# A two-layer hybrid decoder step with expert retrieval: modulation split over the first unit, first norm's shift and scale as columns, fewer mask loads, a trimmed inverse, second norm's rows in the score buffer

## The diff under test

- Four pieces of layer 0's modulation (shift and scale of the first norm) run ahead; the other twenty run at twenty seams of the first unit, among them the seven half seams of the inverse and conv0, which had none.
- For the first four pieces of each layer the result is also transposed on TensorE into modT, columns per channel. The first norm no longer applies shift and scale; they are applied where the transposed h leaves PSUM: on ScalarE with per-partition scale and bias for prompt tiles, on VectorE for the batch tile. mod_a is no longer loaded.
- The ring W alternates slots through all units, holds weights only (and the batch tile's state and cache), and is one chunk deeper at the places where mod_a and mod_b stood. The second norm's rows and the gate go to J, the score buffer, after the attention has been read out of it.
- The masks are loaded in full for the first and the batch tile of a layer, one 128-column part for the second tile, and nothing for the third and fourth.
- Level 0 of the inverse uses transposes of BT in place of two groups of matmuls with identity; the last level no longer updates X; the copies of the identity into X and XT are gone.

```diff
-CHUNKS = ["mod_a", "conv0", "conv1", "conv2", "swq", "z", "misc", "state", "cache",
-          "wo0", "wo1", "mod_b", "wq0", "wq1", "wq2", "wq3"]
+CHUNKS = ["conv0", "conv1", "conv2", "swq", "z", "misc", "state", "cache",
+          "wo0", "wo1", "wq0", "wq1", "wq2", "wq3"]
...
-MOD_SEAMS = dict(swq=1, z=1, misc=1, qkv=1, decay=1, kk=1, state=1, scores=1, softmax=1, pv=1, conv2=1, hswq=1)
-assert sum(MOD_SEAMS.values()) == MB
+FIRST = 4
+MOD_SEAMS = dict(swq=1, z=1, misc=1, qkv=1, decay=1, kk=1, **{f"half{i}": 1 for i in range(LEVELS)},
+                 state=1, scores=1, softmax=1, pv=1, conv0=1, conv2=1, hswq=1)
+assert sum(MOD_SEAMS.values()) == L * MB - FIRST
+MASKS = 2 * P + 2 * P + LEVELS * P + 1 + NB
+
+
+def chunks(u):
+    return [c for c in CHUNKS if u % UNITS == TILES or c not in ("state", "cache")]
+
+
+SIDE = [sum(len(chunks(v)) for v in range(u)) % 2 for u in range(L * UNITS)]
...
-            for _ in rows(0):
+            spare = rows()
+            for _ in range(FIRST):
+                next(spare)
...
-                sp.dma_start(masks[:], ins["masks"][tile]).then_inc(s["masks_in"], 16)
-                last = ["before0", "before1"]
-                for c in CHUNKS:
-                    i = CHUNKS.index(c) % 2
-                    if c in ("state", "cache") and not batch:
-                        continue
+                if tile == 0 or batch:
+                    sp.dma_start(masks[:], ins["masks"][tile]).then_inc(masks_in, 16)
+                elif tile == 1:
+                    sp.dma_start(masks[:, 2 * P:3 * P], ins["masks"][tile, :, 2 * P:3 * P]).then_inc(masks_in, 16)
+                    ...
...
+                        wait("mix_sb", 1)
+                        settle()
+                        sp.dma_start(g1, mod_rows(layer, batch, 2 * D, D)).then_inc(w_in["gate1"], 16)
+                        sp.dma_start(J[:, 0, 0:2 * D], mod_rows(layer, batch, 3 * D, 2 * D)).then_inc(w_in["norm2"], 16)
...
+                    if last[at] is not None:
+                        if last[at][1] == "state":
+                            sp.wait_ge(s_stored, 16 * (layer + 1))
+                        else:
+                            waiter(sp, last[at][0])(*freed[last[at][1]])
+                        settle()
+                    last[at] = (u, c)
...
-                for i in range(2):
-                    wait("hT_ps", i + 1)
-                    A.copy(hT[:, 4 * i:4 * i + 4, :], four(B[i])).then_inc(s["hT_sb"], 1)
+                if not batch:
+                    for i in range(2):
+                        wait("hT_ps", i + 1)
+                        for k in range(4 * i, 4 * i + 4):
+                            last = A.activation(hT[:, k, :], four(B[i])[:, k - 4 * i, :], ACT.Identity,
+                                                bias=modT[:, layer, k, 0:1], scale=modT[:, layer, KC + k, 0:1])
+                        last.then_inc(s["hT_sb"], 1)
...
-                    wait("u1_ps", i + 1)
-                    A.copy(U1[:], h3(B[0][:])).then_inc(s["u1_sb"], 1)
+                    if i:
+                        wait("u1_ps", i)
+                        A.copy(U1[:], h3(B[0][:])).then_inc(s["u1_sb"], 1)
...
+                for n in range(L * MB):
+                    if n:
+                        store(n - 1)
+                    if n and n + 2 < L * MB:
+                        act.wait_ge(mod_ps, n)
+                        if n >= 2:
+                            act.wait_ge(mod_out[n % 2], 16 * (n // 2))
+                            act.wait_ge(modT_sb, min(FIRST, n - 1) if n <= MB else FIRST + min(FIRST, max(n - 1 - MB, 0)))
+                        load(n + 2)
...
+                    if j < FIRST:
+                        dve.wait_ge(modT_ps, FIRST * l + j + 1)
+                        V.tensor_copy(modT[:, l, 4 * j:4 * j + 4, :], ACC[n % 2][:, 0:36].rearrange("p (k c) -> p k c", c=9)).then_inc(modT_sb, 1)
...
-                last = V.scalar_tensor_tensor(out, src, rs, gain, ALU.mult, ALU.mult)
-                if shift is not None:
-                    link(last)
-                    last = V.tensor_tensor(out, out, shift, ALU.add)
-                return last
+                if gain is None:
+                    return V.tensor_scalar(out, src, rs, None, ALU.mult)
+                link(V.scalar_tensor_tensor(out, src, rs, gain, ALU.mult, ALU.mult))
+                return V.tensor_tensor(out, out, shift, ALU.add)
...
-                dve.wait_ge(w_in["mod_a"], 16 * (u + 1))
-                norm(wait, 1, x[:], h[:], A1, sh1).then_inc(s["h_normed"], 1)
+                norm(wait, 1, x[:], h[:], None, None).then_inc(s["h_normed"], 1)
+                if batch:
+                    for i in range(2):
+                        wait("hT_ps", i + 1)
+                        k = slice(4 * i, 4 * i + 4)
+                        shift, gain = (modT[:, layer, n + 4 * i:n + 4 * i + 4, 1:9] for n in (0, KC))
+                        out = hT[:, k, :].rearrange("p k (b t) -> p k b t", b=NB)
+                        full = [P, 4, NB, SLOTS]
+                        link(V.tensor_tensor(out, B[i][:].rearrange("p (k b t) -> p k b t", k=4, b=NB),
+                                             gain.unsqueeze(3).to_broadcast(full), ALU.mult))
+                        V.tensor_tensor(out, out, shift.unsqueeze(3).to_broadcast(full), ALU.add).then_inc(s["hT_sb"], 1)
...
-                V.tensor_copy(X, again(ident[:], H))
-                V.tensor_copy(XT, again(ident[:], H))
...
+                wait("level_b", 1)
+                V.tensor_tensor(XT, again(ident[:], H), BT[:], ALU.subtract)
                 for i in range(LEVELS):
                     yield f"half{i}"
                     wait("xu_ps", i + 1)
-                    V.tensor_tensor(X, X, h3(B[2][:]), ALU.subtract)
-                    V.tensor_tensor(XT, XT, h3(B[3][:]), ALU.subtract).then_inc(s["x_level"], 1)
+                    if i == 0:
+                        last = V.tensor_tensor(X, again(ident[:], H), h3(B[2][:]), ALU.subtract)
+                    else:
+                        if i + 1 < LEVELS:
+                            V.tensor_tensor(X, X, h3(B[2][:]), ALU.subtract)
+                        last = V.tensor_tensor(XT, XT, h3(B[3][:]), ALU.subtract)
+                    last.then_inc(s["x_level"], 1)
...
+                dve.wait_ge(w_in["norm2"], 16 * (u + 1))
...
+                    if j < FIRST:
+                        pe.wait_ge(mod_sb, n + 1)
+                        for q in range(4):
+                            last = T.transpose(ACC[n % 2][:, 9 * q:9 * q + 9], modrow[n % 4][:, P * q:P * q + P], ident[0:9, 0:9])
+                        last.then_inc(modT_ps, 1)
...
+                    if i == 0:
+                        turn(lambda j: BT[:, j, :], B[2:3], "xu_ps", none)
+                        yield "half0"
+                        yield "level0"
+                        continue
+                    wait("x_level", i)
                     for hh in range(H):
                         last = T.matmul(B[0][:, P * hh:P * hh + P], BT[:, hh, :], X[:, hh, :], start=True, stop=True)
                     last.then_inc(s["u1_ps"], 1)
                     yield f"half{i}"
-                    wait("u1_sb", i + 1)
+                    wait("u1_sb", i)
                     for hh in range(H):
-                        T.matmul(B[2][:, P * hh:P * hh + P], XT[:, hh, :], U1[:, hh, :], start=True, stop=True)
+                        if i + 1 < LEVELS:
```

More of the change, by code:

```diff
@@ L59 @@
 PER_UNIT = dict(
-    x_in=16, masks_in=16, x_mid=16, x_stored=16, xp_in=32, h_normed=1, hT_ps=2, hT_sb=2, conv_ps=3, uT_sb=1, swq_ps=1, swq_sb=1,
+    x_in=16, x_mid=16, x_stored=16, xp_in=32, h_normed=1, hT_ps=2, hT_sb=2, conv_ps=3, uT_sb=1, swq_ps=1, swq_sb=1,
     z_ps=1, z_sb=1, misc_ps=1, misc_sb=1, conv_sum=1, conv_silu=1, tail_kept=1, dt_in=1, gb_act=1,
     qkv_ps=3, qkv_sb=3, qk_normed=1, qkT_ps=2, qkT_sb=2, grow=1, g_ps=1, gcol_sb=1, diff_sb=1,
-    decay_sb=1, kk_ps=1, at_sb=1, level_b=LEVELS, u1_ps=LEVELS, u1_sb=LEVELS, xu_ps=LEVELS,
+    decay_sb=1, kk_ps=1, at_sb=1, level_b=LEVELS, u1_ps=LEVELS - 1, u1_sb=LEVELS - 1, xu_ps=LEVELS,
     x_level=LEVELS, ks_ps=1, rhs_sb=1, u_ps=1, u_sb=1, o_ps=1, dn_done=1,
@@ L67 @@
     keys_sb=4, square_sb=4, root_sb=4, top_sub=1, top_exp=1, topk_sb=1, acc_ps=1, x_out=1)
-AHEAD = dict(x_mid=16, x_stored=16, wq_ps=2)
+AHEAD = dict(x_mid=16, x_stored=16)
 HEAD = ["norm1", "conv0", "conv1", "conv2", "hswq", "hz", "hmisc"]
@@ L159, in trunk @@
         sel = sb("sel", [P, P])
-        masks = sb("masks", [P, 2 * P + 2 * P + LEVELS * P + 1 + NB])
+        masks = sb("masks", [P, MASKS])
+        modT = sb("modT", [P, L, 2 * KC, 9])
         iota = sb("iota", [P, TOPK])
@@ L190, in trunk @@
         s = {n: sem(n) for n in PER_UNIT}
-        w_in = {c: sem("in_" + c) for c in CHUNKS + ["keys"]}
+        w_in = {c: sem("in_" + c) for c in CHUNKS + ["keys", "norm2", "gate1"]}
```

(139 more changed lines are left out.)

## What the kernel has to compute

```python
mod = silu(c) @ w_ada + b_ada                     # 9 rows of c, 6 x 1024 columns
sh1, sc1, g1, sh2, sc2, g2 = split(mod, 6)
h = rmsnorm(x, norm1_g) * (1 + sc1) + sh1
proj = h @ w_in
o_dn = deltanet(proj, ...)                        # conv, then a triangular solve per head
o_sw = sliding_window_attention(proj, ...)
x = x + g1 * (concat([o_dn, o_sw]) @ w_out)
h2 = rmsnorm(x, norm2_g) * (1 + sc2) + sh2
s = einsum('thpd,hpnd->thpn', h2 @ wq, sub_keys)  # top 16 x 16 -> 16 experts per head, 8 heads
a = gelu(einsum('td,tkd->tk', h2, u_tab[idx])) * gate
x = x + g2 * einsum('tk,tkd->td', a, v_tab[idx])  # 128 expert rows of each table per token
```

## Baseline

| what | before |
| --- | --- |
| median of three runs | 4345.22 us |
| profiled execution, its own time | 4338.44 us |
| its span in the trace | 4336.6 us |
| busy: TensorE / VectorE / GpSimd / ScalarE | 84% / 62% / 54% / 24% |
| DMA moved | 1527.72 MB, mean 352 GB/s |
| granted TensorE clock, mean | 0.932 of full speed |

### One profiled run, no edit

How to read it: one execution, slowest core, us unless ns; L and a number is a source line. 1 busy time by engine, 2 the same in 40 slices (tenths; PEclk the granted TensorE clock), 3 DMA queues, 4 the chain that set the end, 5 groups by cost and what they waited for, 6 DMA issues and landing times.

```text
span 4336.6 us, 45555 instructions
## 1 busy us (share of the span) xinstructions
PE 3660.1 (84%) x15180; PEld 2168.1 (50%) x15180; DVE 2698.8 (62%) x6307; ACT 1034.7 (24%) x2478; POOL 2348.3 (54%) x2218
## 2 busy tenths in 40 slices
PE   7778789888888888879888888888888888899766
PEld 1546356544644555656456444644564455456522
DVE  1234674876776586538667666776587657664575
ACT  0111322232132222112321322132213121312122
POOL 0000475477467547434764577467647764674455
PEclk9888899999999999889999999999999998998989
DMA  7626799999999999699999999999999999997988
GB/s 272 256 100 224 285 389 406 376 375 399 395 363 384 379 382 347 250 322 377 378 356 384 348 394 391 414 375 405 393 414 381 387 389 366 377 364 298 331 327 341
DMA packets 362538, 1527.72 MB, mean 352 GB/s; under 512 B 44952, under 2 KB 46872, under 8 KB 340512
## 3 DMA queue, kind: packets, MB, share of 16 engines
q0 software_dynamic: 316480, 1151.48, 69.7%
q1 hardware_dynamic: 39632, 316.42, 18.6%
q10 hardware_dynamic: 6192, 56.91, 3.5%
HBM read 1505.45 MB, written 21.22 MB: 352 GB/s over the span
## 4 chain that ended last, share of the span: by engine, by line
PE 48%; DVE 21%; DMA 14%; issue 7%; POOL 6%; ACT 4%; SPq 0%; DVEq 0%; POOLq 0%; ACTq 0%
PE ACC L1387 20%; DVE ubuf L1133 6%; PE B L1191 6%; DMA vbuf<-in_peer_v,idxs 5%; PE B L1367 4%; DMA ubuf<-in_peer_u,idxs 4%; PE ACC L1159 3%; DMA W<-in_w_big 3%; PE B L1354 3%; POOL ubuf L526 3%; POOL vbuf L535 3%; PE B L1198 2%; PE B L1222 1%; PE B L1169 1%; DVE qkvT L854 1%
## 5 line engine op out<-in xcount | busy, mean ns | idle before, releaser
L1387 PE MATMUL ACC<-vbuf,diag 128*128 128x512 f32 x4352 | 2092.6, 629 | 381.4 <-ACT diag L725 221.2
L526 POOL DMA_INDIRECT ubuf<-in_peer_u,idxs x1088 | 1181.8, 1086 | 1396.8 <-issue 735.1
L1387 PEld LDWEIGHTS ACC<-vbuf,diag 128*128 128x128 f32 x4352 | 838.6, 202 | 1431.4 <-issue 1017.1
L535 POOL DMA_INDIRECT vbuf<-in_peer_v,idxs x1088 | 1150.2, 1057 | 566.0 <-issue 325.8
L1133 DVE CUSTOM_DVE_ANT_0 ubuf<-ubuf,h2p 128x1024 f32<-128x1024 f32 x960 | 1141.8, 1221 | 183.1 <-DMA ubuf<-in_peer_u,idxs 182.6
L725 ACT ACTIVATE diag<-ident,a 128x128 f32<-128x128 f32 x1024 | 355.4, 395 | 966.2 <-DVE a L1092 959.7
L733 ACT ACTIVATE a<-a 128x2 f32<-128x2 f32 x544 | 110.5, 203 | 864.8 <-DVE a L1133 864.3
L1367 PEld LDWEIGHTS B<-hT,W 128*128 128x128 f32 x2560 | 296.4, 195 | 31.3 <-issue 29.6
L1191 PEld LDWEIGHTS B<-hT,W 128*128 128x128 f32 x2560 | 297.3, 196 | 25.9 <-issue 14.9
L1367 PE MATMUL B<-hT,W 128*128 128x128 f32 x2560 | 297.9, 278 | 10.7 <-DMA W<-in_w_big 10.1
L1191 PE MATMUL B<-hT,W 128*128 128x128 f32 x2560 | 298.5, 279 | 9.6 <-DMA W<-in_w_big 8.3
(11 more groups left out here) (252 smaller groups left out, 3331.4 us busy)
## 6 DMA issues: line engine op xcount, KB each, us to landing
W<-in_w_big SPq DMA_DIRECT2D x110, 2048.0 KB, 10.8
ubuf<-in_w_ada ACTq DMA_DIRECT2D x16, 2048.0 KB, 8.4
ubuf<-in_peer_u,idxs POOLq DMA_INDIRECT x1088, 6.9
vbuf<-in_peer_v,idxs POOLq DMA_INDIRECT x1088, 7.0
vbuf<-in_w_ada ACTq DMA_DIRECT2D x8, 2048.0 KB, 8.7
W<-dram_mod SPq DMA_DIRECT2D x10, 1536.0 KB
W<-in_w_misc SPq DMA_DIRECT2D x10, 1056.0 KB, 8.2
W<-dram_mod SPq DMA_DIRECT2D x10, 1024.0 KB
```

The source lines that it names most:

```text
L526: g.indirect_dma_start(out=ubuf[:, i % R, e % G, :], out_offset=None, in_=ins["peer_u"], in_offset=off).then_inc(u_in[e % SLOTS_UV], 16)
L535: g.indirect_dma_start(out=vbuf[:, v // G % R, v % G, :], out_offset=None, in_=ins["peer_v"], in_offset=off).then_inc(v_in[v % SLOTS_UV], 16)
L1387: last = T.matmul(ACC[c][:], diag[:, i % R, j, :], vbuf[:, i % R, j, 512 * c:512 * c + 512], start=k + j == 0, stop=k == end - 1 and j == ...
```

## Forecast, written ahead of the run

The serial chain was taken to bind until the first gathers near 478 us, then DMA bytes at about 390 GB/s. First unit -65 + 57 - 20 = -28 us, later units 27 less: sum -55, so 4290 us, range 4262 to 4322.

## Timing with the edit

Run time went down by 1.7%.

The changed kernel takes 4272.73 us (median; 4268.32 to 4275.49) against 4344.68 us for the kernel before, a ratio of 0.983, 95% interval 0.9815 to 0.9846: 72 us faster. Its profiled execution has a span of 4273.7 us against 4336.6.

The account below looks back on a forecast made before the run.

Parts of the forecast that it names:

- The front: First unit, before the returning pieces: net -65 us from fewer pieces, no store and reload, and prefetched weights, less added costs.
- 56 and 10 were counted for this: Start of the first unit: leaving four pieces in front takes off 8 x 7.0 = 56 us, store and reload about 10.
- 13 set against it: Start of the first unit: 13 us added for first loads sharing DMA with conv0, conv1 and masks, transposes and column scaling.
- 12 were counted: First projections of the first unit: prefetched weights give about 12 us more.
- The eight pieces: First unit, seven inversion levels and conv0: returning pieces cost +52 us, plus about 5 for layer-1 pieces that also transpose.
- The step that next to nothing of a piece hides in a level: First unit's inverse: TensorE waits for ScalarE only 0.59 us per level, so pieces cost nearly their full time, +52 with conv0.
- The deeper ring: First unit: removes the 8.33 us wait in wq and a similar one in the next conv, about 14 us together.
- The later units' bytes: Later units: 13.7 MB fewer at 390 GB/s is 35 us, counted as 27 because some fall where DMA has slack.
- The step that the shorter inverse stays hidden in the later units: Later units: with DMA nearly always busy, the trims to engine work stay hidden and gain nothing.

## Review

### Why the prediction was right, and where its terms were wrong

The kernel was forecast at 4290 us, 55 faster; it takes 4272.73, 72 faster, within the range of 4262 to 4322. **The main cause: the gathers of expert rows start 23.8 us earlier, and the work behind that start is 48 us shorter (72 less 23.8), of which fewer bytes and the shorter inverse make up some 35.** Loading the 13.7 dropped MB again cost 15 us, the old inverse in all units 23 (3 of them before the gathers), and both together with the old load times 44. With these three put back the kernel still took 29.4 us less than the kernel before beside it, 20.4 of it at the first gather: about 9 us are assigned to no part. The unchanged kernel's own times spread by 13 to 22.

- **The front, forecast 65 us earlier: measured 65.9.** Moving eight pieces of 7.0 us away, and no longer storing and reloading the first norm's rows, puts conv0 at 61.20 us in place of 114.57, 53.4 earlier: 56 and 10 were counted for this, and 13 set against it. The projections then take 40.5 us to the start of misc in place of 53.0. This 12.5, for which 12 were counted, was right in size. Of the two causes named for it, a weight slot that was still taken and competing loads, the first was wrong. The 13.27 us piece of the chain was not conv1's load, which waited for the first norm's rows to leave its slot, but conv2's: it starts at 123.90, just as conv0's matmuls end and free the slot. TensorE stood still for weights 10.5 us in these projections before (6.26, 0.61 and 3.63), and 1.9 us in the whole run after. Three loads of w_ada (the modulation's weights) for layer 1 were issued in the same microseconds, as this timeline of the kernel before shows; after the change no w_ada load goes out between 45.28 and 109.60 us. With the loads held back to their old events the stretch was as short (57.43 to 98.38 us), so the deeper ring did not do it. It was as short too with all twelve pieces in front (116.54 to 156.22 us), where again no w_ada load goes out in it. So the competing loads are the cause that is left; no run put them back alone.

```profile
123.91 0.37 ACTq L743 DMA_DIRECT2D ubuf<-in_w_ada  x1
...
125.07 0.76 ACTq L743 DMA_DIRECT2D ubuf<-in_w_ada  x1
...
126.72 0.36 ACTq L743 DMA_DIRECT2D vbuf<-in_w_ada  x1
```

- **The eight pieces, forecast to cost 57 us where they went: about 47.** Seven went into the seven levels of the first unit's inverse, one to conv0 of the next unit. The levels grew by 37.0 us (the changed kernel's lead over the old one shrank from 65.5 to 28.5) while the shorter inverse took 4.9 off them (seen by putting the old one back), so the pieces cost 41.9 there, and conv0's cost 5.5. The step that next to nothing of a piece hides in a level, since TensorE waits there for only 0.59 us, was right for that wait, but left out TensorE's clock. Between idle gaps the levels ran at a granted clock of 0.77 before; with a piece in each it was 0.97. So matmul pairs that took 0.43 us, the level of 1.2 GHz, took 0.22, that of 2.4 GHz: in six of the seven levels the second group's sixteen matmuls went from 3.54 to 3.79 us down to 2.05. With the twelve pieces in front again the clock was 0.72, and that group took 3.65 to 3.79 us. Two stretches of the levels, before and after (granted clock third from last):

```profile
214.00:284.00 70.00, 51.14 (x221) 36.35 (x220) 20.72 (x37) 6.41 (x12) 0.00 (x0) 0.77 0.17 62
```

```profile
150.00:255.00 105.00, 85.28 (x296) 30.34 (x294) 27.32 (x48) 4.34 (x9) 0.00 (x0) 0.97 0.51 185
```

  The Trainium skill (TensorE: Matmul & The Clock Gate, What's actually happening) says that the clock has these two levels and is granted by how busy the engine was; this trace agrees. In all, the split itself is worth about 11 us: with twelve pieces in front the kernel took 4283.9.

- **The deeper ring, forecast to take away waits of 14 us in the first unit: nothing.** This step failed in reading the chain. The 8.33 us DMA piece in wq (the projections behind the second norm) ran beside TensorE's own work on the other slot. What the engine waited is in the view of waits (who waited for what: us in total, times, longest us); before, in all ten units, for wq and for the first projections:

```profile
PE B L1367 <- DMA W<-in_w_big: 10.1, 8, 3.0
PE B L1191 <- DMA W<-in_w_big: 8.3, 3, 6.3
```

  After, the like piece (343.61, 8.38 us) still stands in the chain. With every early load held back to its old event the kernel took 4272.37 us.

- **The later units' bytes, forecast 27 us: about 15.** The four times with the bytes put back spread by 21 us, so the size is rough, and 27 is not excluded. The step took 390 GB/s, the rate of the full slices, as a ceiling, and so nearly each byte as time. The whole stretch runs at 372, and with the bytes put back, in the shortest of the four executions, at 375 and only 1 to 9 us longer than in two executions of the change: a busy share of 0.97 was not a bound on bytes alone. The Trainium skill (Perfetto Trace Analysis, Identifying the Most-Contended Engine) advises to judge DMA by the HBM rate and not by occupancy, since sixteen engines make occupancy misleading; on occupancy these runs agree.

- **The step that the shorter inverse stays hidden in the later units, since DMA is busy there, failed.** The shorter inverse is worth about 20 us in the nine later units. The gathers are issued round by round as the engines pass their seams, so a longer chain holds up the next rounds: with the old inverse, and no more bytes, the DMA share fell from 0.97 to 0.96 and the stretch from first to last gather grew from 3800 to 3819 us. Lined up with the change, it lost 7 us in the levels of layer 0's batch unit alone and some 3 in those of each of the next three units, and 1 us or less in those of the other later units.

- **Not foreseen: the batch units give back about 10 us each.** The second norm's rows now come late there. In the last unit TensorE's first wq chunk waited for the rows after the change, and for weights before (chain of waits, after and then before):

```profile
3921.56 46.33 DMA J<-dram_mod
```

```profile
4008.81 34.79 DMA W<-in_w_big
```

  In the queue the rows now stand behind 1 MB of keys, which they preceded before; with the weights behind them held back, and the rows issued later too, they came as late. That the keys are the cause was not tried. In both kernels DMA is slow while these rows go out: 198 GB/s at full busy share between 3932 and 3956 us after the change (403 between 3880 and 3905), and 199 between 4005 and 4030 us before it.

Two errors too high (the ring's 14 and the bytes) and two too low (the inverse and the returning pieces) largely cancelled; that the total came within 17 us is partly luck. About 9 of these 17 are the part that no run assigns.

### What to carry to other kernels

A DMA piece on the chain of waits need not be a wait: before counting it, look up in the view of waits what the engine really stood still. In this loop, where in-order engines issue the loads, a DMA share of 0.97 did not mean that bytes alone set the time; bytes and engine chains both paid, each at about half of its full price (15 us of 35 for the bytes, and some 20 us in nine units for an inverse that is 4.9 us longer in the first unit). Work put into the gaps of a sparse TensorE chain cost less than its own length here, 41.9 us for seven pieces of 6.96 us, since its neighbours then ran at the higher clock.

### What was unexpected of the hardware

- Seven 6.96 us pieces between small matmuls raised the granted clock of that stretch from 0.77 to 0.97 and, in six of the seven levels, nearly halved the time of the group of small matmuls behind them (0.43 to 0.22 us a pair).
- At the start of the changed kernel three loads of w_ada go out beside those of conv0, conv1, x and the masks; the third landed 27.31 us after its issue, where the median of such loads is 8.7. Whether conv1's load is part of this is open: with it held back until the first norm, conv0's matmuls began at 57.43 us in place of 61.20, but with it as in the change they began anywhere from 58.57 to 62.43.
- While the last batch unit's rows of the second norm go out (eight rows of DRAM, each broadcast to sixteen partitions), the core's DMA moves 198 GB/s at full busy share; while the rows of the prompt tile before it go out (one row broadcast to all partitions, 3438 to 3453 us), it moves 411.
